# Second mixer issued in finer pieces: convolution taps a tile step later, z chain in six pieces, low half of the products a step later

## What was changed

The first tap of each xbc convolution is planned one tile step after its input's product instead of in the same step. The z epilogue, before one step for product, SiLU and product, then the squares, and 7 and 3 steps later the root and both normalizations, is now a generator: product; SiLU; second product; squares; root; and then the scaling and the high half of a pair of tiles in one step and its low half in the next. The low halves of the short convolution's product and of the first merged block are made one step later than their high halves; that of the second merged block stands where it did. No operation is added or dropped.

```diff
@@ ep_xbc
                 def steps():
                     tag = f"m2{L}{b}"
+                    yield
                     yield from self.conv(tag, 4, f"m_conv_w_2{L}", 4 * b, 24, s.cin, dst,
@@ ep_sc_b
                 self.step("m2_sc_b", s, n, acc, i, short[n])
-                self.tmp.give(short[n])
+
+                def low():
+                    self.step("m2_sc_in", s, n, short[n])
+                    self.tmp.give(short[n])
+                self.defer(1, low)
@@ ep_z
                 self.step("m2_z", s, b, acc, i, tmp, xn.rms)
-                self.tmp.give(tmp)
-                total = self.squares(s.x[:, 4 * b:4 * b + 4, :], [(self.dve, "m2_yz", L, b)])
-
-                def finish():
+
+                def rest():
+                    yield
+                    self.step("m2_silu", s, b, tmp)
+                    yield
+                    self.step("m2_yz", s, b, tmp)
+                    self.tmp.give(tmp)
+                    yield
+                    total = self.squares(s.x[:, 4 * b:4 * b + 4, :], [(self.dve, "m2_yz", L, b)])
+                    yield from pause(4)
                     r = self.inverse_rms(total, 512, 2)
-                    self.defer(3, lambda: scale(r))
-
-                def scale(r):
+                    yield from pause(3)
+                    late = None
                     for j in range(4 * b, 4 * b + 4, 2):
-                        tmp = self.tmp.take()
-                        self.step("m2_yn", s, j, r, tmp)
-                        self.tmp.give(tmp)
+                        tmp2 = self.tmp.take()
+                        self.step("m2_normed", s, j, r, tmp2)
+                        if late:
+                            self.step("m2_yn", s, *late)
+                            self.tmp.give(late[1])
+                        late = j, tmp2
                         yn.ready[j:j + 2] = [[(self.dve, "m2_yn", L, j)]] * 2
+                        yield
+                    self.step("m2_yn", s, *late)
+                    self.tmp.give(late[1])
                     self.release(r)
-                self.defer(7, finish)
+                self.spread(rest())
@@ ep_merge
                 self.step("m2_merge", s, b, acc, i)
+                if b == 0:
+                    self.defer(1, lambda: self.step("m2_merged", s, b))
+                else:
+                    self.step("m2_merged", s, b)
@@ vector_program
     def m2_z(s, b, acc, i, tmp, r):
-        y = s.x[:, 4 * b:4 * b + 4, :]
...
         dve.mark("acc", acc.n)
+
+    def m2_yz(s, b, tmp):
+        y = s.x[:, 4 * b:4 * b + 4, :]
         v.wait_ge(act, "m2_silu", s.L, b)
...
-    def m2_yn(s, j, r, tmp):
+    def m2_normed(s, j, r, tmp):
...
+
+    def m2_yn(s, j, tmp):
         hi, lo = s.yn.hi[:, j:j + 2, :], s.yn.lo[:, j:j + 2, :]
         v.wait_ge(act, "m2_yn_hi", s.L, j)
@@ scalar_program
-    def m2_z(s, b, acc, i, tmp, r):
+    def m2_silu(s, b, tmp):
         a.wait_ge(dve, "m2_z", s.L, b)
```

More of the change, by code:

```diff
@@ L2008, in m2_sc_b, with m2_sc_in @@
         dve.mark("acc", acc.n)
+    def m2_sc_in(s, n, tmp):
         hi, lo = s.yain.hi[:, 4 * n:4 * n + 4, :], s.yain.lo[:, 4 * n:4 * n + 4, :]
@@ L2068, in m2_merge, with m2_merged @@
         e.tensor_tensor(g, g, y, ADD).then_inc(dve.inc("m2_merge", s.L, b), 1)
+    def m2_merged(s, b):
+        g = s.sgm[:, 4 * b:4 * b + 4, :]
         hi, lo = s.merged.hi[:, 4 * b:4 * b + 4, :], s.merged.lo[:, 4 * b:4 * b + 4, :]
@@ L2183, in vector_program @@
         fox_divide, fox_values, ma_q, ma_scores, ma_values, m2_start, m2_conv_in, m2_c, m2_x, m2_dt,
-        m2_short_scale, m2_sc_b, m2_gate_m, m2_gate_a, m2_ya, reuse, m2_z, m2_yn, m2_merge, ss_cum, ss_rows, ss_x, ss_xe,
+        m2_short_scale, m2_sc_b, m2_gate_m, m2_gate_a, m2_ya, reuse, m2_z, m2_yz, m2_normed, m2_yn, m2_merge, m2_merged, m2_sc_in, ss_cum, ss_rows, ss_x, ss_xe,
         ss_cb, ss_mask, ss_out, ple_split, ple_proj, ple_gate, final)}
@@ L2551, in scalar_program @@
         fox_values, ma_scores, ma_turn, ma_values, m2_start, m2_dt, m2_short_tmp, m2_sc_b, m2_sigmoid_m, m2_sigmoid_a,
-        reuse, m2_z, m2_yn, m2_merge, ss_cum, ss_rows, ss_b, ss_state, ss_decay, ple_split, ple_gate)}
+        reuse, m2_silu, m2_normed, m2_merge, ss_cum, ss_rows, ss_b, ss_state, ss_decay, ple_split, ple_gate)}
     for name, args in k.plan:
```

## The computation

```python
def hybrid_mixer_2(u, w_in, sc_conv_w, sc_w_out, m_conv_w, m_conv_b, m_dt_bias, m_A_log, m_D,
                 m_norm, m_w_out, w_o):
    proj = u @ w_in                                   # 1024 -> 10 x 1024 and 32 columns
    sc_b, sc_c, sc_x, m_z, m_xbc, m_dt, gate_a, gate_m = jnp.split(proj, PROJ_SPLITS, axis=-1)
    y_a = (sc_b * causal_depthwise_conv(sc_c * sc_x, sc_conv_w)) @ sc_w_out
    xbc = jax.nn.silu(causal_depthwise_conv(m_xbc, m_conv_w) + m_conv_b)
    xs, bm, cm = jnp.split(xbc, (SSM_INNER, SSM_INNER + SSM_GROUPS * SSM_STATE), axis=-1)
...
    y = ssd_chunked(...)                              # Mamba-2 scan in chunks of 128
    y = (y + m_D[:, None] * xh).reshape(b, s, SSM_INNER)
    y_m = grouped_rmsnorm(y * jax.nn.silu(m_z), m_norm, SSM_GROUPS) @ m_w_out
    merged = jax.nn.sigmoid(gate_a) * y_a + jax.nn.sigmoid(gate_m) * y_m
    return merged @ w_o
```

## The kernel as it stood

| | before |
|---|---|
| time, median of 3 runs | 2332.64 us (2332.05 to 2348.36) |
| profiled execution, time and span | 2321.32 us, span 2319.5 us |
| PE busy | 2243.4 us (97%) |
| DVE busy | 1544.1 us (67%) |
| ACT busy | 1217.5 us (52%) |
| mean granted TensorE clock | 0.986 |
| DMA | 163 GB/s |

### One profiled run, no edit

The page is one execution under the profiler, slowest core; times in us unless marked ns, Lnnn a source line. Parts: engine busy times, 40 slices in busy tenths (PEclk is TensorE's granted clock), DMA queues, the critical chain, the costliest instruction groups (busy, mean ns, idle before and its releaser), DMA issues. The chain is left out here.

```text
span 2319.5 us, 42637 instructions
## 1 busy us (share of the span) xinstructions
PE 2243.4 (97%) x18658; PEld 2182.1 (94%) x18658; DVE 1544.1 (67%) x2044; ACT 1217.5 (52%) x1626; POOL 6.0 (0%) x12
## 2 busy tenths in 40 slices
PE   7999899999999999999998999999999999999998
PEld 7999899988999999998898999999999988899998
DVE  6655765466665765688767666576558886667655
ACT  5444643345444544556756544464445576645444
POOL 0000000000000000000000000000000000000000
PEclk9999899999999999999999999999999999999999
DMA  7654332333665566465444666555645554456662
GB/s 218 197 194 155 109 92 69 114 128 119 200 193 163 182 192 200 141 186 155 137 146 148 194 200 194 186 167 182 195 151 181 165 156 130 141 189 186 200 197 92
DMA packets 261674, 379.23 MB, mean 163 GB/s; under 512 B 11536, under 2 KB 146704, under 8 KB 261360
## 3 DMA queue, kind: packets, MB, share of 16 engines
q1 hardware_dynamic: 260880, 373.69, 51.7%
q0 software_dynamic: 608, 2.82, 0.4%
HBM read 375.42 MB, written 1.05 MB: 162 GB/s over the span
## 5 line engine op out<-in xcount | busy, mean ns | idle before, releaser
L1533 DVE TENSOR_TENSOR w_lo<-w_raw,w_hi 128x1024 fp32r<-128x1024 f32 x708 | 852.2, 1223 | 401.7 <-ACT w_hi L2219 400.6
L1094 PE MATMUL acc<-xn_hi,w_hi 128*128 128x256 f32 x3712 | 1051.8, 283 | 48.8 <-DVE w_lo L1533 43.9
L1094 PE MATMUL acc<-xn_lo,w_hi 128*128 128x256 f32 x3712 | 1035.9, 279 | 0.0
L1094 PE MATMUL acc<-xn_hi,w_lo 128*128 128x256 f32 x3712 | 1035.2, 279 | 0.0
L2219 ACT CAST w_hi<-w_raw 128x1024 fp32r<-128x1024 f32 x708 | 727.0, 1047 | 482.5 <-PE acc L1094 466.4
L1094 PEld LDWEIGHTS acc<-xn_hi,w_hi 128*128 128x128 f32 x3712 | 705.2, 190 | 61.2 <-DVE w_lo L1533 47.5
L1094 PEld LDWEIGHTS acc<-xn_lo,w_hi 128*128 128x128 f32 x3712 | 707.1, 190 | 1.5 <-issue 1.4
L1094 PEld LDWEIGHTS acc<-xn_hi,w_lo 128*128 128x128 f32 x3712 | 705.1, 190 | 0.0
L1094 PE MATMUL acc<-g_hidden_hi,w_hi 128*128 128x256 f32 x704 | 195.2, 277 | 0.0
L1094 PE MATMUL acc<-g_hidden_lo,w_hi 128*128 128x256 f32 x704 | 195.2, 277 | 0.0
L1094 PE MATMUL acc<-g_hidden_hi,w_lo 128*128 128x256 f32 x704 | 195.2, 277 | 0.0
(11 more groups left out here) (372 smaller groups left out, 2918.9 us busy)
## 6 DMA issues: line engine op xcount, KB each, us to landing
w_raw<-w_in_dram SPq DMA_DIRECT2D x188, 512.0 KB, 3.9
w_raw<-ffn_wg_dram SPq DMA_DIRECT2D x88, 512.0 KB, 4.6
w_raw<-ffn_wu_dram SPq DMA_DIRECT2D x88, 512.0 KB, 4.2
w_raw<-ffn_wd_dram SPq DMA_DIRECT2D x88, 512.0 KB, 4.1
w_raw<-ffn_w_gate_dram SPq DMA_DIRECT2D x44, 512.0 KB, 4.6
w_raw<-ffn_w_up_dram SPq DMA_DIRECT2D x44, 512.0 KB, 4.4
w_raw<-ffn_w_down_dram SPq DMA_DIRECT2D x44, 512.0 KB, 3.8
w_raw<-m_w_out_dram SPq DMA_DIRECT2D x32, 512.0 KB, 4.2
```

Source lines behind the costliest of these rows:

```text
L1094: return e.matmul(out, lhs, rhs, start=start, stop=True, skip_group_check=True)
L1533: e.tensor_tensor(lo, k.raw_view(i), hi.bitcast(F32), SUB).then_inc(dve.inc("w_lo", i), 1)
```

## A guess before measuring

Tensor engine bound, with idle time from late weight splits in ScalarE's and VectorE's order; savings of 7 us (z), 2 us (output) and 3 us (in front) make 12 of 2332.6 us, or 2321 us, range 2312 to 2334.

## Measured

The edit saved 1.4% of the run time.

| | before | after |
|---|---|---|
| time, median | 2332.35 us (4 runs, 2329.92 to 2348.36) | 2303.83 us (4 runs, 2301.07 to 2304.99) |
| ratio, 95% interval | | 0.9858 (0.9827 to 0.9889) |
| profiled execution, time and span | 2321.32 us, span 2319.5 us | 2304.88 us, span 2303.1 us |
| mean granted TensorE clock | 0.986 | 0.989 |

The kernel became 1.4% faster. The medians are 28.5 us apart; the ratio's interval makes it 26 to 40 us. The forecast was 2321 us, from 2312 to 2334: the direction was right, the size too small by more than half.

What follows compares the result with a forecast made beforehand.

Steps and rivals of the forecast that it cites:

- What bounds it: Second mixers' six stretches: tensor engine bound, busy 651.9 of 677 us; idle from late weight splits in ScalarE's and VectorE's order.
- How much of the idle time goes: Second mixers: 7 of 10.4 us in z stretches, 2 of 6.3 in output stretches, 3 of 8.5 in front.
- What idle time costs: Same stretches: 12 us of idle time removed counted as 12 us of time; a little clock might return, not counted.
- The way to the other side: Last z block's late normalized tiles, two temporaries: first output tiles or splits wait, 2 to 3 us a layer; with scan, 2337.

## Looking back

### Why the forecast had the right direction and less than half the size

The forecast was 2321 us, 12 us less than before, and gave "faster by over 1%" a chance of 0.06, since that would need nearly all of the 25 us in which TensorE is idle. Nearly all of it went, and the kernel became 1.4% faster.

**What bounds it: right.** The forecast said that TensorE stops in the mixer because the low halves of the weights come late from VectorE, held up behind the mixer's own chains in two in-order engines. From the first convolution input of the first mixer to its last merge TensorE waited 10.4 us for these low halves, and 1.5 us for the z chain's own root, which the forecast did not name. The main cause of the measured outcome is this: the z chain (product, SiLU, second product, squares, root and normalization of a block of 512 z columns) and the convolutions' first tap made ScalarE and VectorE wait for each other with the next weights' splits behind them. Before, a z block behind another took them 16.3 us, 5.0 us of it VectorE's waits for ScalarE; planned in pieces a tile step apart it takes 12.0 us with one wait of 1.05 us (the third block, before and after), and TensorE's idle time from the first z product to the last merge falls from 8.3 and 8.4 us a layer to 0. With the z chain alone in pieces the kernel took 2310.8 us against 2336.0 (ratio 0.9869), with the convolutions' first tap alone 2323.5 us (0.9938), with the products' low halves alone 2336.7 us (0.9987, no difference). The Trainium skill says, on the page "TensorE: Matmul & The Clock Gate", in the table at its head, that ScalarE and VectorE take their instructions strictly first in, first out; the trace agrees: ScalarE sat idle for 1.29 us until it could square the z block, with the cast of the next weights behind it, and ran that cast only afterwards, without a wait of its own.

**How much of the idle time goes: wrong, the first term that failed.** Of 25.1 us of idle time the forecast let 12 go: two thirds of z's 10.4, a third of the output product's 6.3, a third of the 8.5 in front. From the first convolution input of each mixer to its last merge all of it went: 16.7 us in z and output and 7.2 us in front. The other 1.3 us stand ahead of that input, where the diff does nothing. The reason given for the rest ("VectorE's work there is unchanged") did not compare that work with the time it has: VectorE is busy for 65 and ScalarE for 53 of the 95 us from the first z product to the last merge, and in a whole z block, where they have most to do, for 11.2 and 10.2 us, where TensorE's own work takes 12.0. So neither was the limit once the waits were filled, and there was no reason to keep a share of the stalls. For the output product the argument was that only one of two merges is pulled apart. But its stalls were mostly not the merge's: the last z block's chain runs after the first output tiles have begun, and they went with the z chain alone: its run had no idle time there, with the merge as before. The merge's and the short convolution's part gave nothing that was shown.

**What idle time costs: wrong, the second term.** The forecast counted a microsecond of idle time as a microsecond and left out that TensorE's own work took longer as well where it was held up. From the first convolution input to the last merge the two mixers became 37.3 us shorter (25.0 from the first z product on, 12.3 ahead of it) where 23.9 us of idle time stood (8.3 + 8.4 + 3.6 + 3.6). The other 13.4 us are busy time of TensorE for the same matmuls. About half of it is the clock. Each mixer is taken here in two stretches, from the first convolution input to the first z product and from there to the last merge. In the kernel before, the clock fell once in each of the four: it was 0.83 in one 10 us row of three of them (1070 to 1080, 1250 to 1260 and 1850 to 1860 us), and 0.89 and 0.94 in two rows of the fourth (2010 to 2030 us). One minus the clock, times the length, is 1.7 us each time, 6.8 us in all; after the change the clock is 1.00 in all four. The first two falls, and between them a stall without one (columns as above: length, busy time of PE first, clock third from the end):

```profile
1070.00:1080.00 10.00, 7.23 (x51) 7.23 (x52) 10.00 (x15) 6.48 (x7) 0.00 (x0) 0.83 0.51 156
1230.00:1240.00 10.00, 6.72 (x53) 6.12 (x52) 7.26 (x11) 6.73 (x8) 0.00 (x0) 1.00 0.37 111
1250.00:1260.00 10.00, 7.72 (x53) 7.52 (x53) 7.26 (x11) 6.94 (x9) 0.00 (x0) 0.83 0.51 154
```

The Trainium skill, page "TensorE: Matmul & The Clock Gate", section "Part 1: The HAM clock gate", says that the default state is the throttled one and that activity releases it, between 1.2 and 2.4 GHz; the trace agrees in the direction: before, the clock is 0.83 from 1070 to 1080 us, where TensorE was busy for 7.23 of 10 us, and again 0.83 from 1250 to 1260, with 7.72 of 10 behind 6.72 of 10 from 1230 to 1240, and both are gone with the stalls. It is not a fixed price: from 1230 to 1240 us itself the clock was 1.00, and with the z chain's tail (the normalization) alone in pieces 5 us of idle time a layer were left from the first z product on and the clock stayed at 1.00 there, where with its head (all ahead of the root) alone 4.8 and 4.5 us were left and it was 0.98.

Nor did a lower clock make the stretch longer as long as the feeding engines set its length, as far as two kernels show it. From the first z product to the last merge the clock was 0.96 in one layer and 0.98 in the other, and the times were 94.5 and 95.0 us with the convolutions' first tap alone changed, 95.5 and 95.6 us with the products' low halves alone changed: with the lower clock TensorE was idle for 7.0 instead of 8.6 us, and for 8.0 instead of 8.3. In these two kernels and in the one before, the four z products came in 44.6 us in both layers. What such a stretch can lose is its length minus TensorE's undisturbed time for the same matmuls, here 95 minus 83 us.

The remaining 6.6 us of longer busy time are in part the slower of two paces of the matmuls (last section): from the first z product to the last merge the kernel before had it from about 1220 to 1250 us and from 2030 us on, the changed kernel nowhere. That is an estimated 2 to 3 us, 3.9% of these times. The rest was not traced further; a part of it is likely to be the gaps' edges, where an end is modelled.

**The way to the other side: did not occur.** It was that the last z block's normalized tiles come too late for the output product, or that a temporary held for three steps stalls the splits. In the changed kernel PE waits for no normalized tile, and for weight halves only 1.2 us in the first mixer.

**The scatter: not foreseen.** The mixers' gain of 37.3 us lies inside the measured 26 to 40 us. The two profiled executions show only 16.4 us of it, since 16.1 us were lost again before the first mixer and 4.8 us between and behind the two, in work that the diff does not touch.

### What to carry to other kernels

When a busy engine waits for operands that two in-order engines prepare among other work, look for places where these two hand one chain to and fro, and plan each piece a step later, so that the stream that feeds the busy engine fills the waits. Then compare, in the densest block, each feeding engine's work with the busy engine's own time (here VectorE's 11.2 us with TensorE's 12.0): if it fits, expect all of the idle time to go, and not a share of it. A share over the whole stretch (here 0.69 and 0.56) hides how narrowly it fits. Take as the gain the stretch minus the busy engine's undisturbed time for the same work, which holds the clock's loss as well, and compare stretches at marks of equal work, since two executions differ elsewhere by more than a part of such a change is worth.

### What the runs showed of the hardware

TensorE has two paces at the same granted clock. These are the same 100 us of two executions, the kernel before and then the changed one, in a feed-forward part that the diff does not touch, both wholly busy at a clock of 1.00:

```profile
600.00:700.00 100.00, 100.00 (x885) 100.00 (x884) 66.01 (x69) 46.67 (x54) 0.00 (x0) 1.00 0.64 200
```

```profile
600.00:700.00 100.00, 100.00 (x852) 100.00 (x851) 65.46 (x70) 46.96 (x54) 0.00 (x0) 1.00 0.61 187
```

885 matmuls and 852, or 113.0 and 117.4 ns each, 3.9% apart. The changed kernel itself had the faster pace from 100 to 200 us (x881), and with the products' low halves put back it had x885 in the stretch above. From one start to the next the timelines show 0.113 or 0.118 us. With the z chain alone in pieces the second layer's z and output stretch had the faster one and took 82.8 us; the first layer's had the slower one from about 1250 us on and took 83.9 us. So the pace changes within an execution, at different places in each, and it is likely, though not shown, that it makes most of what the runs of one kernel differ by (before: 2325.01 to 2349.18 us in 24 runs). What sets it stays open.

Also, a table load of ScalarE cost 1.28 us and nothing behind it that can be seen: after the load at 1230.43 us in the changed kernel the SiLU began at 1231.72. The Trainium skill, page "ScalarE: Activation LUTs", section "What ACT_TABLE_LOAD costs", has about 1283 ns for the load, which the trace agrees with, and about 1380 ns more for a drain, which no line here shows.
